# First stage of a hybrid decoder block: the next chunk's lower gate products and their silu moved ahead of the window attention's outputs and normalisation

### What does this kernel compute?

```python
h = rmsnorm(x, pre_mix_norm[l])
q_r, k_r, v_r, g_r, q_s, k_s, v_s, gate_r, gate_s = jnp.split(h @ w_in[l], SPLIT_IDX, axis=-1)
# retention, by chunks of 128 tokens, 4 heads, state s of (128 x 256) a head
qk = jnp.einsum('bnihd,bnjhd->bnhij', q, k) * decay[None, None]
o_inner = jnp.einsum('bnhij,bnjhe->bnihe', qk, v)
def step(s, kv_n):
    return chunk_decay * s + kv_n, s
o = o_inner + o_cross            # o_cross: q_dec times the state before the chunk
ret = (o - mu) * lax.rsqrt(var + EPS)
ret = (jax.nn.silu(g_r) * ret)   # g_r: 1024 columns
# window attention: 128 queries against 256 keys a block, 8 heads, 2 key heads
m = jnp.maximum(jnp.max(s, axis=-1, keepdims=True), sink)
p = jnp.exp(s - m)
p = p / (jnp.sum(p, axis=-1, keepdims=True) + jnp.exp(sink - m))
out = jnp.einsum('bgrnij,bnjgd->bnigrd', p, vv)
```

### What does the change do?

On TensorE the product of chunk c+1's lower 512 gate columns (`g_lo`) goes ahead of chunk c's window attention outputs (`win_out`) and state increment (`kv`). On VectorE the silu of that half (`silu(c + 1, 0)`) goes ahead of chunk c's window normalisation (`win_norm`) and its state update (`state`). No instruction is added or removed, and ScalarE, GpSimd and the DMA queues keep their order.

```diff
@@ -771,10 +771,11 @@
                 v_hi(c + 1)
             else:
                 pe_mix(pe, 0, 0)
+            if more:
+                g_lo(c + 1)
             win_out(c)
             if more:
                 kv(c)
-                g_lo(c + 1)
                 g_hi(c + 1)
 
     def act_squares(act, c):
@@ -990,10 +991,11 @@
             if more:
                 ksvs(c + 1)
             gated(c)
+            if more:
+                silu(c + 1, 0)
             win_norm(c)
             if more:
                 state(c)
-                silu(c + 1, 0)
 
     def pool_root(pool, c):
```

### What did one profiled run look like?

One profiled execution on the slowest core, in us unless ns is written; L12 is line 12 of the kernel. 1 busy time (PEld: TensorE's weight loads), 2 busy tenths in 40 slices (PEclk: granted clock), 3 DMA queues, 4 the chain that ended last, 5 costly groups with the idle time before them and its releaser, 6 DMA issues.

```text
span 2052.4 us, 49580 instructions; the slowest of 8 cores (2036.6 to 2052.4 us)
## 1 busy us (share of the span) xinstructions
PE 1962.8 (96%) x16425; PEld 1378.1 (67%) x16556; DVE 1167.2 (57%) x1963; ACT 829.1 (40%) x1820; POOL 785.9 (38%) x1008
## 2 busy tenths in 40 slices
PE   6999999989999989999999998999999979999997
PEld 3556666657777778778778776888888834444443
DVE  4875666657776624444444445666656645555553
ACT  4544554545555532323323335666666601111111
POOL 4303444434343235545522232566663311122211
PEclk9999999999999999999999999999999989999999
DMA  9958888977778898787555537556665875554441
GB/s 172 200 94 186 171 196 188 193 176 191 178 172 161 150 199 220 216 224 198 155 155 152 132 121 255 167 181 183 186 183 163 272 262 179 185 180 164 175 164 72
DMA packets 343577, 368.00 MB, mean 179 GB/s; under 512 B 214816, under 2 KB 269216, under 8 KB 338464
## 3 DMA queue, kind: packets, MB, share of 16 engines
q1 hardware_dynamic: 327168, 331.26, 57.2%
q0 software_dynamic: 15296, 22.55, 8.0%
q10 hardware_dynamic: 864, 11.01, 1.6%
HBM read 210.87 MB, written 125.83 MB: 164 GB/s over the span
## 4 chain that ended last, share of the span: by engine, by line
PE 80%; DMA 8%; DVE 4%; issue 3%; ACT 2%; SPq 1%; POOL 1%; DVEq 0%; ACTq 0%; POOLq 0%
PE bank L1879 18%; PE bank L1548 13%; PE bank L1207 10%; PE bank L594 9%; PE bank L1200 8%; PE bank L588 7%; PE bank L1262 5%; DMA PTs<-P 3%; DMA u_s<-uo 2%; PE bank L396 2%; PE bank L406 2%; DMA xb<-xprev 1%; PE bank L686 1%; PE bank L692 1%; PE bank L720 1%
## 5 line engine op out<-in xcount | busy, mean ns | idle before, releaser
L1548 PE MATMUL bank<-hb,wu 128*128 128x256 bf16 x2560 | 303.5, 273 | 14.4 <-ACT u L1626 9.5
L1879 PE MATMUL bank<-wv,uc 128*128 128x512 bf16 x1255 | 282.8, 382 | 12.0 <-DVE f L1988 10.7
L1548 PEld LDWEIGHTS bank<-hb,wu 128*128 128x128 bf16 x2560 | 249.2, 98 | 48.7 <-issue 18.4
L594 PE MATMUL bank<-winA,xT 128*128 128x512 bf16 (+1 forms) x1225 | 245.5, 347 | 3.3
L1207 PE MATMUL bank<-xTg,wg 128*128 128x256 bf16 x2048 | 235.8, 274 | 3.6 <-DMA xTg<-xT_s 3.4
L1879 PEld LDWEIGHTS bank<-wv,uc 128*128 128x128 bf16 x1280 | 125.8, 98 | 164.3 <-issue 15.1
L1207 PEld LDWEIGHTS bank<-xTg,wg 128*128 128x128 bf16 x2048 | 200.9, 98 | 31.3 <-issue 4.0
L588 PE MATMUL bank<-xT,winA 128*128 128x128 bf16 x3336 | 202.4, 219 | 0.0
L588 PEld LDWEIGHTS bank<-xT,winA 128*128 128x128 bf16 x3336 | 189.1, 98 | 7.4
L594 PEld LDWEIGHTS bank<-winA,xT 128*128 128x128 bf16 x1288 | 114.5, 98 | 108.8 <-issue 3.3
L1410 POOL TENSOR_TENSOR mT<-t,t 128x512 bf16<-128x512 f32 x64 | 81.0, 1266 | 198.2 <-DVE t L1371 198.2
(11 more groups left out here) (141 smaller groups left out, 3356.8 us busy)
## 6 DMA issues: line engine op xcount, KB each, us to landing
u_s<-uo SPq DMA_DIRECT2D x128, 256.0 KB, 3.1
uT<-u_s SPq DMA_DIRECT2D x16, 2048.0 KB, 7.9
xin<-x SPq DMA_DIRECT2D x32, 512.0 KB, 4.9
xres<-x SPq DMA_DIRECT2D x32, 512.0 KB, 5.0
out<-xres SPq DMA_DIRECT2D x32, 512.0 KB, 3.5
cx<-out SPq DMA_DIRECT2D x16, 1024.0 KB, 6.4
out<-cx SPq DMA_DIRECT2D x32, 512.0 KB, 2.6
wv<-wv_s SPq DMA_DIRECT2D x14, 1024.0 KB, 15.0
```

The lines of the kernel that those rows point to most:

```text
L594: ins = pe.matmul(bank[b][:, off:off + n], lhsT=xT[c % 3][:, k, :], rhs=winA[:, k, c0:c0 + n], start=(k == 0), stop=(k == 7))
L1548: ins = pe.matmul(bank[b][:, t * 256:(t + 1) * 256], lhsT=wu[q][:, p - 1, k, t * 128:(t + 1) * 128], rhs=rhs(k), start=(first and t == 0 a ...
L1879: ins = pe.matmul(bank[b][:], lhsT=lhs(k // 2, k % 2), rhs=wv[p][k // 8][:, k % 8, :], start=(first and k == 0), stop=(k == 15), skip_grou ...
```

### What were the times without the change?

| | |
|---|---|
| median of 3 runs | 2058.13 us (2054.22 to 2059.99) |
| the profiled execution's own time | 2054.0 us |
| its span, slowest core (core 6) | 2052.4 us |
| spans of the 8 cores | 2036.6 to 2052.4 us |
| mean granted clock, cores | 0.991 to 0.995 |
| PE busy | 1962.8 us (96%) |
| DVE busy | 1167.2 us (57%) |
| ACT busy | 829.1 us (40%) |
| POOL busy | 785.9 us (38%) |

### Faster or slower?

Run time went up by 1.4%.

| | before | after |
|---|---|---|
| median | 2059.06 us (4 runs, 2054.22 to 2060.29) | 2087.76 us (4 runs, 2085.17 to 2089.26) |
| ratio | 1 | 1.014, 95% interval 1.0123 to 1.0156 |
| span of the profiled execution, slowest core | 2052.4 us (core 6) | 2085.6 us (core 3) |
| the first stage, first to last update of S, median of the 8 cores | 527.7 us | 559.5 us |
| mean granted clock of the cores | 0.991 to 0.995 | 0.991 to 0.994 |

A forecast was written before the change was run, and what follows sets the result against it. The prediction took TensorE to bound the first stage: 60 us of standing still over 31 chunks, less 19 us of PTs waits, makes 41 us more. It forecast 2099 us, range 2080 to 2117.

The forecast's parts named there:

- TensorE bounds the stage and has 1.2 us of slack to the state update: First stage, usual chunk: TensorE's products follow without a gap; S ended at 612.14, the next window scores started at 613.33.
- TensorE will stand still about 1.95 us in each of 31 chunks, 60 us: TensorE before the next chunk's window scores: 6.5 us from the value products' end, where it was 4.6; 60 us in all.
- The terms of the sum: Value products' end to window scores: tanh 2.05 us after gate products start, silu 0.77 later, taking 0.69, normalisation and state 2.89, semaphore 0.1.
- the semaphore: Last term before the window scores: an estimated 0.1 us.
- Nearly all of the 19.1 us of waits for the transposed weights will go: TensorE ahead of the window outputs: 1.8 us of lower gate products cover the PTs waits, 19.1 us in 11 chunks.
- The strongest way to the other side: tanh is long done when VectorE gets there, and S ends in time, 2040 us: First stage: TensorE doesn't wait on S as reckoned, only the PTs waits go, about 2040 us; chance of faster 0.04.

### Why the change made the kernel slower, and where the prediction held

**The main cause.** In the first stage TensorE was busy without a gap in an undisturbed chunk, one without a wait for the transposed weights PTs, and VectorE's normalisation and state update release the PSUM banks that the next chunk's scores write. The change puts the silu, which must wait for the lower gate products and their tanh, ahead of both on an in-order engine. The time from the end of the value products to the next chunk's first window scores grows from 4.60 to 6.28 us, and an undisturbed chunk from 16.91 to 18.59 us. The two halves of the change, run alone, tell which does it: with TensorE's order changed alone the kernel was 4.9 us slower than before, with VectorE's order changed alone about 103 us slower, with both 28.7 us. The halves don't add: with TensorE's order the gate products and the tanh come 0.92 us earlier in the chunk, which repairs part of what VectorE's order breaks; and with VectorE's order alone a lower clock came on top (0.50 to 0.58 over 3 us in 9 of the last 14 chunks of core 2). With both halves, but the silu put between the normalisation and the state update, the loss was 23.1 us. The undisturbed chunk grew by 0.68 us with TensorE's order alone, 2.60 with VectorE's alone, 1.68 with both and 1.27 with the silu in between; each time sums of row durations had said so to within 0.1 us, but for the 1.68, which was forecast as 1.95.

The Trainium skill, TensorE: Matmul & The Clock Gate, in its section "Architectural detail: the array is 16× 32×32, not 1× 128×128", calls ScalarE's and VectorE's queues strict FIFO. The trace agrees: VectorE stood idle for 2.65 us ahead of the silu although the window outputs, which the normalisation behind it needed, began 1.09 us before the silu started (616.35 against 617.44).

**"TensorE bounds the stage and has 1.2 us of slack to the state update": held.** S ended 1.2 us before the next window scores started. Even TensorE's part alone used up more than that: the window outputs started 1.73 us later behind the value products, and the window scores waited 0.52 us for S.

**"TensorE will stand still about 1.95 us in each of 31 chunks, 60 us": right mechanism, size too large.** It was 1.68 us, so 52 us for 31 chunks. The terms of the sum add up to 6.52 us, which is 1.92 over the 4.60 of before; the forecast put it at 1.95. The sum took the silu's whole 0.69 us where the normalisation starts 0.61 us behind the silu's start, and it took 2.89 us from the start of the normalisation to the end of S. The latter had in it a short wait for the second group of window outputs: the two denominators took 0.40 us of the timeline before and 0.22 us after, because after both outputs had long been there, and the stretch took 2.70 us. Against that the semaphore took 0.15 us where 0.1 was estimated.

**"Nearly all of the 19.1 us of waits for the transposed weights will go": held as a sum, in part by luck.** Over the whole stage the wait had a median of 17.5 us over the cores before and of 4.8 us after, so about 13 us of it went. Between the first and the last update of S, where the stage is measured, it was 14.4 us before and 2.6 us after. 30 periods at 1.68 us would have been 50.4 us, and that stretch grew by 31.8 us, so 18.6 us were given back, some 7 us more than the fall of the named wait. The forecast counted the named waits alone; it came out because waits cost more than themselves before and less than themselves after, which it had not reckoned with. Before, the stretch took 20.4 us more than 30 undisturbed chunks of 16.91 us, 6 us more than the waits named in it; after, it took only 1.8 us more than 30 chunks of 18.59 us, less than the waits named in it. For in the order of after S waits for the silu and not for the window outputs, and a late PTs is largely hidden behind that. Core 6 of after, in a chunk whose PTs came late:

```profile
443.84 0.64 PE L720 MATMUL bank<-vs,PTs 128*128 128x65 bf16 x16 [1.13 <-DMA PTs<-P]
...
446.48 0.39 PE L668 MATMUL bank<-qrT,krT 128*128 128x128 bf16 x4
...
447.38 0.59 PE L686 MATMUL bank<-bias,ident 128*128 128x512 bf16 x2 [0.52 <-DVE S L968]
```

The wait of 1.13 us was followed by one of only 0.52 us for S, where it is 0.94 us otherwise, and by none for the normalisation, where it is 0.42 us; the window scores came 18.87 us behind those of the chunk ahead, 0.3 us over the usual.

A piece of the 6 us of before is visible too: there a chunk had a wait of 3.80 us for PTs and took 22.2 us, 5.3 over the usual, and the granted clock stood at 0.72 over the 6 us that began with the end of the wait. Timeline of core 6 of before, and the two stretches:

```profile
436.87 0.65 PE L720 MATMUL bank<-vs,PTs 128*128 128x65 bf16 x16 [3.80 <-DMA PTs<-P]
...
438.17 4.92 PE L594 MATMUL bank<-winA,xT 128*128 128x512 bf16 x15
```

```profile
430.00:436.00 6.00, 3.07 (x15) 1.16 (x12) 2.01 (x6) 2.22 (x4) 4.93 (x7) 1.00 0.89 111
436.00:442.00 6.00, 5.13 (x32) 2.62 (x33) 2.60 (x9) 0.49 (x1) 1.04 (x1) 0.72 0.99 253
```

The gate products took 4.92 us there and 3.62 us in an undisturbed chunk. That wait cost its own time and 1.5 us behind it, most of which are the slower products; what else makes up the 6 us was not followed up.

**The total.** Forecast were 41 us more and 2099 us; measured were 28.7 us more and 2087.76 us, inside the range of 2080 to 2117. Of the 12 us between them 8 are the stall's size. Most of the other 4 lie between the stage, which grew by 31.8 us, and the median time of the program: the two traced executions are 33 us apart (2054.0 and 2087.12 us), but the one of before was 5 us faster than the median of its runs.

**"The strongest way to the other side: tanh is long done when VectorE gets there, and S ends in time, 2040 us": didn't happen.** VectorE had finished what stands ahead of the silu 2.65 us before the silu could start.

### What carries over to other kernels?

Before an operation is moved up on an in-order engine, ask what it waits for at its new place, and what the operations that it now precedes release: here both the wait and the 0.6 us of work went between a producer and the banks that the bottleneck engine needed next. Reckon the time from a fixed event on the bottleneck engine to its next blocked instruction, before and after, from row durations; it gave each chunk's growth to within 0.3 us, while the sum of the two waits (39 us in the profile, against 52 us for 31 chunks at 1.68 us) named the right instructions and not the price. Filler work on TensorE ahead of a DMA wait repays only in the chunks that wait, and the same order delays in every chunk what stands behind the filler: TensorE's order alone took the waits for the transposed weights from 17.5 to 4.5 us and still left the kernel 4.9 us slower.

### What did the runs show of the hardware?

Short stalls that come back in every chunk can go with a lower clock of TensorE. After the change the window scores usually stood behind waits of 0.42 and 0.94 us in the rows, and on cores 3 and 6 the granted clock over the next 3 us was 1.00 in all chunks of the first stage but one of core 3 (0.67). With VectorE's order changed alone the two waits were 1.34 us (1.45 in one of the last 14 chunks) and 0.94 us, and on core 2 the granted clock over those 3 us was 0.50 to 0.58 in 9 of the last 14 chunks and 1.00 in the other 5. Each of the 9 took some 1.5 us more. By the rows, 32 products of 128 columns took 2.95 us behind such a stall and 1.96 us otherwise. A single wait of 3.80 us, before the change, was followed by a clock of 0.72 over 6 us. The runs don't show what parts the 9 chunks from the 5. The Trainium skill, TensorE: Matmul & The Clock Gate, section "What's actually happening", has two states of the array's clock, 1.2 and 2.4 GHz; a granted clock of 0.52 over 3 us is nearly the lower of the two, and the trace agrees.
